# Latents ahead of angles, inverse roots by logarithm and exponential, first attention's values for two blocks of queries in one product

## The chip, the cores and the metric

The kernel runs on one core of one Trainium2 chip. The metric is the time of one execution on the device in microseconds (us). Five engines run side by side, each through its own list of instructions: TensorE (PE in the profile; PEld is its weight loads), VectorE (DVE), ScalarE (ACT), GpSimd (POOL) and SyncE (SP, which here only issues transfers). They meet at semaphores: an instruction waits until a counter has reached a number. TensorE writes to PSUM banks, from which VectorE and ScalarE fetch.

## The reference

Two transformer blocks follow one another on 2048 tokens of width 1024, in float32. What this case touches:

```python
def rms_norm(x, g):                       # also rms_norm_2, layer_norm, layer_norm_2
    inv = lax.rsqrt(jnp.mean(xf * xf, axis=-1, keepdims=True) + RMS_EPS)
    return (xf * inv).astype(x.dtype) * g
...
cos, sin = rope_cos_sin(positions, x_q.dtype)
q = (rms_norm(x_q, q_norm_g) @ w_uq)          # 4 heads, 128 + 64 rotated
kv = (rms_norm(x_kv, kv_norm_g) @ w_ukv)      # keys 128 and values 128 per head
k_rope = apply_rope(k_rope_raw, cos, sin)
def attend(args):                             # for each block of 128 queries
    s = (qn . k_nope + qr . k_rope) * scale
    p = softmax(where(pq >= positions, s, neg))
    return einsum('bhqk,bkhd->bqhd', p, v)
...
x = layer_norm(alpha * x + mix, ln_g, ln_b)   # end of the first block
# second block: c_kv through rms_norm_2, sparse attention, hgrn2, layer_norm_2
```

## The kernel before

Features lie on the partitions and tokens along the free axis. The tokens go in G = 4 groups of TB = 512, and a group in BG = 4 blocks of P = 128 queries. One Python generator per stage lists the steps, and every engine walks the same list and does its part of each step, so the order of the list is the order on every engine. Results of TensorE go through a ring of 6 PSUM banks (`bank`), handed out in that order; two more banks, `o_acc`, hold sums of the first attention.

**The opening** (`first_pair_steps`, four groups): two tiles of the key-value latent (`kv`), the raw rotated keys (`krope`), the sum of squares (`kv_sq`), the next group's first `kv`, four tiles of keys (`k_nope`, L2415) and four of values (`v`, L2421). ScalarE takes the root into `std` (L1317), VectorE its reciprocal into `rstd` (L1721), and multiplies the latent `lat` by it (L1723). VectorE's list begins with the casts of the positions (L1713 to L1717) and with `rope_args`, the eleven instructions that make the angles of group 0; only then come the reciprocal and the latent. After them it turns the keys (`rotate_keys`). The product L2415 waits for L1723.

**The first attention** (`mla_units`, `mla_steps`): a unit is one block of queries and one head, 16 in a group, block after block. A unit has these parts: its *score* on TensorE (16 + 16 matmuls written in the program, L2497 and L2504, each sent as two instructions, into four banks of 32 queries by 2048 keys), the four evictions with mask and maximum on VectorE (L1862), the bias of the exponential (L1741 to L1747, small instructions), one piece of the mask of a later block (L1733), four exponentials on ScalarE (L1430), four transposes on VectorE (L1876) into the one buffer `turned_1`, which lies in `lat`, and the *value* product on TensorE (L2514: 16 matmuls in the program, 32 sent, stationary 128x128 values, moving 128 columns of `turned_1`). The list runs score 0, score 1, value 0, score 2, value 1, and so on: value u-1 stands behind score u. VectorE's list is strictly unit after unit: evictions, bias, mask, transposes of u, then evictions of u+1. After each block come a small sum (L2521), the inverse of the sums, its spread over the partitions (`share`, L2527), and the blend with the gate into `y_all` (L1894, L1898). After each group the output projection follows, and the next group's queries. While the first two groups' attention runs, GpSimd also adds up pairs of weights for the projections (L1174 to L1177).

**The norms**: `root` writes the root into `std`, and VectorE's `reciprocal` of 512 columns stands ahead of each multiplication: `normalise` for the layer norms, `inverse_query_root` for the queries, and the step `c_sq` in the second block, which stands behind the last `level` of the gated recurrence, with the chunks (`chunk`, `v2`) right after it. ScalarE's functions come in tables; an ACT_TABLE_LOAD stands where the next function needs another table.

The lines of the value step:

```python
pe.wait_ge(turned, PARTS * (unit_no(g, u) + 1))
for k in range(NB):
    ins = M(o_acc[i % 2][:, h * P:(h + 1) * P], val[:, k, h * P:(h + 1) * P], turned_1[:, k, :], ...)
ins.then_inc(pv_done, 1)
```

## Time and profile before

| | us |
|---|---|
| median of 3 runs | 3543.56 (3541.99 to 3544.79) |
| the profiled execution's own time | 3533.97 |
| its span, first to last instruction | 3532.0 |
| TensorE busy | 3319.1 (94%) |
| VectorE busy | 2066.5 (59%) |
| ScalarE busy | 1358.4 (38%) |
| GpSimd busy | 706.4 (20%) |
| the four first-attention stretches together | 634.81 |

TensorE's busy share is that of the matmul records; matmuls overlap, so a long record does not mean a long step: a step's length is read from the start of one group of records to the start of the next. The mean granted clock of TensorE is 0.969 of full speed. The chain of work that ended last is TensorE for 78% of the span, VectorE for 10%, ScalarE for 6% and "issue" for 5%.

### The profile page before, as it was taken

The numbers are of one execution on the slowest core, as the hardware profiler recorded it, in microseconds if no ns is written. First come the engines' busy times: TensorE is split into PE (matmuls) and PEld (weight loads), VectorE is DVE, ScalarE is ACT, GpSimd is POOL, SyncE is SP. The second block draws the span as 40 slices with busy tenths as digits, with TensorE's granted clock in tenths as the row PEclk, the third lists the DMA queues.
The fourth block names the chain that finished last, engine by engine and source line by source line (L and its number), as shares of the span: only waits on it lengthen the run. The fifth ranks groups of instructions, "written<-read, shape, count | busy, mean of one in ns | idle before, by whom it ended". The sixth has DMA issues, their size and how long they took to land.

```text
span 3532.0 us, 49781 instructions
## 1 busy us (share of the span) xinstructions
PE 3319.1 (94%) x18464; PEld 2044.8 (58%) x18464; DVE 2066.5 (59%) x4970; ACT 1358.4 (38%) x2595; POOL 706.4 (20%) x1093
## 2 busy tenths in 40 slices
PE   8999999999999999999989999899998898998887
PEld 3444577567656755745567455674555673545656
DVE  4417734773475457435563587835768635878653
ACT  2212312222222313132341465515775514786552
POOL 0016032112101210111121101312351111352011
PEclk9999999999999999989989999999999999998999
DMA  5226135304501420341204211041210041110004
GB/s 192 72 66 245 49 113 167 114 13 125 161 2 50 148 78 1 91 159 54 63 25 146 71 61 33 25 143 60 66 45 1 25 152 54 51 57 1 1 3 129
DMA packets 114159, 275.22 MB, mean 78 GB/s; under 512 B 11096, under 2 KB 12672, under 8 KB 111872
## 3 DMA queue, kind: packets, MB, share of 16 engines
q1 hardware_dynamic: 105584, 256.31, 22.8%
q10 hardware_dynamic: 8336, 15.74, 1.3%
q8 instruction: 148, 2.42, 0.3%
q14 instruction: 91, 0.75, 0.1%
HBM read 239.75 MB, written 32.26 MB: 77 GB/s over the span
## 4 chain that ended last, share of the span: by engine, by line
PE 78%; DVE 10%; ACT 6%; issue 5%; POOL 1%; DMA 0%; SPq 0%; ACTq 0%; DVEq 0%; POOLq 0%
PE bank L2342 24%; PE bank L2356 17%; PE o_acc L2514 6%; PE bank L2497 6%; PE bank L2744 3%; PE bank L2631 3%; PE bank L2504 3%; PE bank L2663 3%; PE bank L2756 2%; PE o_acc L2770 2%; PE bank L2593 1%; ACT prob_t L1485 1%; DVE tmp L2048 1%; PE bank L2415 1%; ACT index L1628 1%
## 5 line engine op out<-in xcount | busy, mean ns | idle before, releaser
L2342 PE MATMUL bank<-group_even,weights 128*128 128x512 f32 x1152 | 507.6, 598 | 11.2 <-DMA group_even<-in_x_t 5.8
L2342 PE MATMUL bank<-group_odd,weights 128*128 128x512 f32 x960 | 426.7, 600 | 6.2 <-ACT tmp L1471 6.2
L2342 PEld LDWEIGHTS bank<-group_even,weights 128*128 128x128 f32 x1152 | 218.4, 192 | 275.5 <-issue 275.3
L1430 ACT ACTIVATE probs<-probs,stat 128x512 f32<-128x512 f32 x256 | 181.7, 711 | 431.6 <-DVE stat L1747 431.6
L2342 PEld LDWEIGHTS bank<-group_odd,weights 128*128 128x128 f32 x960 | 181.9, 192 | 225.6 <-issue 225.2
L2514 PEld LDWEIGHTS o_acc<-lat,val 128*128 128x128 f32 x2048 | 242.2, 197 | 49.4 <-issue 41.4
L2514 PE MATMUL o_acc<-lat,val 128*128 128x128 f32 x2048 | 251.7, 283 | 12.9 <-DVE lat L1876 12.9
L2497 PE MATMUL bank<-k_nope,q_nope 128*32 128x512 f32 x2048 | 233.0, 595 | 0.0
L1862 DVE CUSTOM_DVE_ANT_0 probs<-bank,mask 128x512 f32<-128x512 f32 x256 | 161.4, 686 | 98.4 <-PE bank L2504 98.4
L2744 PE MATMUL bank<-kh,qa 64*128 64x512 f32 (+3 forms) x816 | 171.1, 501 | 16.0 <-DVE o_sb L2300 7.5
L1876 DVE STREAM_TRANSPOSE lat<-probs 128x512 f32<-128x512 f32 x256 | 168.8, 695 | 20.1 <-ACT probs L1430 20.0
L2356 PE MATMUL bank<-y_all,weights 128*128 128x256 f32 x768 | 172.4, 379 | 1.8 <-issue 1.8
L1619 ACT ACTIVATE prob_t<-bank 128x512 f32<-128x512 f32 (+3 forms) x240 | 116.6, 535 | 137.8 <-PE bank L2756 137.6
L2356 PEld LDWEIGHTS bank<-y_all,weights 128*128 128x128 f32 x768 | 145.6, 190 | 23.6 <-issue 4.1
L2770 PE MATMUL o_acc<-prob_t,v 128*64 128x128 f32 x1680 | 146.2, 282 | 10.7 <-ACT prob_t L1619 6.9
L2770 PEld LDWEIGHTS o_acc<-prob_t,v 128*64 128x64 f32 x1680 | 118.5, 139 | 56.7 <-issue 43.2
L2497 PEld LDWEIGHTS bank<-k_nope,q_nope 128*32 128x32 f32 x2048 | 60.0, 109 | 128.0 <-issue 118.2
L1144 POOL TENSOR_TENSOR y_all<-probs 128x512 f32<-128x512 f32 x32 | 33.4, 1045 | 492.5 <-DVE probs L1979 288.9
L2504 PE MATMUL bank<-k_rope,q_rope 64*32 64x512 f32 x2048 | 124.6, 595 | 0.0
L2744 PEld LDWEIGHTS bank<-kh,qa 64*128 64x128 f32 x816 | 79.2, 198 | 70.1 <-issue 38.7
L2048 DVE TENSOR_SCALAR_CACHE_REDUCE tmp<-index,mids 128x384 uint8<-128x384 f32 (+4 forms) x144 | 98.2, 719 | 11.1 <-POOL mids L1162 10.3
L2756 PE MATMUL bank<-ident,index 128*128 128x128 f32 x514 | 77.2, 292 | 23.7 <-ACT index L1628 21.6
(472 smaller groups left out, 6159.3 us busy)
## 6 DMA issues: line engine op xcount, KB each, us to landing
weights<-in_w_in SPq DMA_DIRECT2D x101, 512.0 KB, 3.6
weights<-w_sums SPq DMA_DIRECT2D x200, 256.0 KB, 3.3
weights<-in_w_out SPq DMA_DIRECT2D x96, 256.0 KB, 3.7
weights<-in_w_in_q SPq DMA_DIRECT2D x28, 512.0 KB, 3.6
weights<-in_w_in_q SPq DMA_DIRECT2D x54, 256.0 KB, 3.3
w_sums<-group_odd SPq DMA_DIRECT2D x10, 1024.0 KB, 4.6
weights<-in_w_i SPq DMA_DIRECT2D x20, 512.0 KB, 3.6
group_odd<-in_x_t SPq DMA_DIRECT2D x8, 1024.0 KB, 8.5
```

What stands on the lines that cost most here:

```text
L1430: A_(p, p, ACT.Exp, scale=QK_DIM ** -0.5, bias=stat[:, 16 + PARTS * (n % 2) + r:17 + PARTS * (n % 2) + r], accum_out=sums_1[:, i % 2, PART ...
L1862: drains(V.tensor_tensor_reduce(out=probs_1[n % 2][:, r * TB:(r + 1) * TB], in0=bank("score", i, h, r)[:], in1=mask[:, i % 2, r * TB:(r + ...
L1876: V.transpose(turned_1[:, :, r * QUAD:(r + 1) * QUAD], probs_1[n % 2][:, r * TB:(r + 1) * TB].rearrange("p (k q) -> p k q", k=NB)).then_in ...
L2048: V.tensor_scalar(tested_dve[:, b, 0:n], index_of(BG * g + b)[:, 0:n], mids[:, b, r:r + 1], 0.0, ALU.is_ge, ALU.add, accum_out=counts[:, b ...
L2342: ins = M(bank(*name)[:], ring[n % SLOTS][:, k * P:(k + 1) * P], rhs[:, k, :], start=(k == 0), stop=(k == chunks - 1))
L2356: ins = M(bank(*name)[:, 0:HALF], ring[n % SLOTS][:, at % 2 * TB + k * P:at % 2 * TB + (k + 1) * P], of[:, k, :], start=(OPENED_BY[m] == m ...
L2497: M(bank("score", i, h, r)[c * QUAD:(c + 1) * QUAD, :].rearrange("p (k n) -> p k n", n=QUAD), q_nope[:, h, b * P + r * QUAD:b * P + (r + 1 ...
L2504: ins = M(bank("score", i, h, r)[c * QUAD:(c + 1) * QUAD, :].rearrange("p (k n) -> p k n", n=QUAD), q_rope[half, h, at:at + QUAD], keys[:, ...
L2514: ins = M(o_acc[i % 2][:, h * P:(h + 1) * P], val[:, k, h * P:(h + 1) * P], turned_1[:, k, :], start=(h == 0 and k == 0), stop=(h == H1 - ...
L2744: ins = M(bank("s2", i, 2 * p + e, c)[:, at:at + end - first], qa[rows, p, (i % BG) * P:(i % BG + 1) * P], kh[rows, a, p, first:end], star ...
L2756: ins = nc.tensor.transpose(bank("p2_t", i, h, c)[:, (k % BG) * P:(k % BG + 1) * P], probs_of(g, u, e)[:, k * P:(k + 1) * P], ident[:])
L2770: ins = M(o_acc[i % 2][e * DH2:(e + 1) * DH2, p * P:(p + 1) * P], v2[:, k, h * DH2:(h + 1) * DH2], prob_slots[2 * (m % 2) + e][:, (k % BG) ...
```

## The change

Three parts.

1. **Opening.** VectorE now frees the bank of the raw keys into a view of `q_rope` (`raw_keys`), scales the latent, copies the keys out, and only then does the casts of positions (group 0), the angles and the rotation. ScalarE's sines stand behind the copies of the values. `pos_k` no longer has a buffer of its own: it lies in the upper half of the new buffer `turned_`, `lat` in the lower half, and for groups 1 to 3 of the queries 512 positions are loaded again into `o_sb` by a transfer that ScalarE issues after the group's last blend.
2. **Roots.** `root` is ln, then exp with scale -0.5, in `std`; all reciprocals of 512 columns go. In the second block the step `c_sq` stands one step earlier, ahead of the last filler, and the multiplication is a step of its own, `c_norm`, behind the last level. A dummy square root of one column stands ahead of the head roots.
3. **First attention.** Two neighbouring blocks with the same head are neighbouring units; their transposes fill the two halves of `turned_` (128 x 16 x 256), and one value product of 256 moving columns serves both. A round of `o_acc`, sums, share and blend is two heads by two blocks instead of four heads by one block. The masks of a block are made four at a time, in units 0, 7, 8 and 15 of a group.

```diff
 def mla_units(g):
-    return [(BG * g + b, h) for b in range(BG) for h in range(H1)]
+    return [(BG * g + 2 * pair + b, h) for pair in range(BG // 2) for h in range(H1) for b in range(2)]
 def mla_steps(g):
     for u, (i, h) in enumerate(units):
+        r = BG * g + u // ROUND
         yield ("score", u)
-        if u > 0:
-            if h == 0:
-                yield ("sums", i - 1)
-            if h == 1 and i % BG > 0:
-                yield from [("share", i - 1), ("blend", i - 1)]
-            yield ("value", u - 1)
+        if u > 0 and u % 2 == 0:
+            if u % ROUND == 0:
+                yield ("sums", r - 1)
+            if u % ROUND == 2 and u > ROUND:
+                yield from [("share", r - 1), ("blend", r - 1)]
+            yield ("value", u // 2 - 1)
         yield ("turn", u)
-    yield from [("sums", i), ("value", u), ("share", i), ("blend", i)]
+    yield from [("sums", r), ("value", u // 2), ("share", r), ("blend", r)]
...
     for lev in range(len(LEVELS) + 1):
+        if pair == 0 and lev == len(LEVELS):
+            yield ("c_sq", g)
         yield from fillers[lev]
         yield ("level", g, pair, lev)
     if pair == 0:
-        yield ("c_sq", g)
+        yield ("c_norm", g)
...
             def root(name, width, e, free=None):
-                drains(A_(std, bank(*name)[:], ACT.Sqrt, scale=1.0 / width, bias=eps[:, e:e + 1]), *name)
+                step(act, A_(std, bank(*name)[:], ACT.Ln, scale=1.0 / width, bias=eps[:, e:e + 1]))
+                drains(A_(std, std, ACT.Exp, scale=-0.5), *name)
...
             for g in range(G):
-                rope_args(g, g)
+                raw_keys(g)
                 wait_drained(dve, "kv_sq", g)
-                step(dve, V.reciprocal(rstd, std))
                 kv_lat = lat[:, 2 * (g % 2):2 * (g % 2) + 2, :]
-                V.tensor_tensor(kv_lat, kv_lat, wide(rstd, 2), ALU.mult).then_inc(k_normed, 1)
-                dve.wait_ge(rope_made, g + 1)
-                rotate_keys(g)
+                V.tensor_tensor(kv_lat, kv_lat, wide(std, 2), ALU.mult).then_inc(k_normed, 1)
                 for h in range(H1):
                     wait_tile(dve, "k_nope", g, h)
                     drains(V.tensor_copy(k_nope[:, h, g * TB:(g + 1) * TB], bank("k_nope", g, h)[:]), "k_nope", g, h)
+                if g == 0:
+                    positions()
+                rope_args(g, g)
+                dve.wait_ge(rope_made, g + 1)
+                rotate_keys(g)
...
                         bias_of(n)
-                        mask_of(i + 1, h)
+                        if u % (2 * ROUND) in (0, 2 * ROUND - 1):
+                            for r in range(PARTS):
+                                mask_of(i + 1, r)
                     elif kind == "turn":
-                        if n > 0:
-                            dve.wait_ge(pv_done, n)
+                        if u % 2 == 0 and n > 0:
+                            dve.wait_ge(pv_done, n // 2)
...
                     elif kind == "value":
-                        u = st[1]
+                        u = 2 * st[1] + 1
                         pe.wait_ge(turned, PARTS * (unit_no(g, u) + 1))
                         for k in range(NB):
-                            ins = M(o_acc[i % 2][:, h * P:(h + 1) * P], val[:, k, h * P:(h + 1) * P], turned_1[:, k, :],
+                            ins = M(o_acc[r % 2][:, e * 2 * P:(e + 1) * 2 * P], val[:, k, h * P:(h + 1) * P], turned_[:, k, :],
```

TensorE's list at the start of the first attention (L2497 and L2504 are a unit's score, L2514 the value product; in the changed kernel L2501, L2508 and L2519), before:

```order
L2497 MATMUL bank<-k_nope,q_nope 32x512 x16
L2504 MATMUL bank<-k_rope,q_rope 32x512 x16
L2497 MATMUL bank<-k_nope,q_nope 32x512 x16
L2504 MATMUL bank<-k_rope,q_rope 32x512 x16
L2514 MATMUL o_acc<-lat,val 128x128 x16
L2497 MATMUL bank<-k_nope,q_nope 32x512 x16
L2504 MATMUL bank<-k_rope,q_rope 32x512 x16
L2514 MATMUL o_acc<-lat,val 128x128 x16
```

And in the changed kernel:

```order
L2501 MATMUL bank<-k_nope,q_nope 32x512 x16
L2508 MATMUL bank<-k_rope,q_rope 32x512 x16
L2501 MATMUL bank<-k_nope,q_nope 32x512 x16
L2508 MATMUL bank<-k_rope,q_rope 32x512 x16
L2501 MATMUL bank<-k_nope,q_nope 32x512 x16
L2508 MATMUL bank<-k_rope,q_rope 32x512 x16
L2519 MATMUL o_acc<-turned,val 128x256 x16
L2501 MATMUL bank<-k_nope,q_nope 32x512 x16
L2508 MATMUL bank<-k_rope,q_rope 32x512 x16
```

Before, behind the transposes of unit u there stood score u+1 and, ahead of that, value u-1. Now value (0, 1) stands behind one score, that of unit 2, as every later value does; the value product that stood in between is gone.

VectorE's list in the same stretch before, from the end of unit 1's evictions to its transposes (L1741 to L1747 are the bias of the exponential, L1733 the mask):

```order
L1741 TENSOR_SCALAR stat<-stat 64x4 [waits drained3,drained4,drained2,drained1]
L1742 SCALAR_TENSOR_TENSOR stat<-stat 64x4 [waits dve_step]
L1744 COPY stat<-stat 32x4 [waits dve_step]
L1747 TENSOR_TENSOR stat<-stat 32x4 [waits dve_step]
L1747 TENSOR_TENSOR stat<-stat 32x4 x3
L1733 TENSOR_SCALAR mask<-prob_t,pos_q 128x512
L1876 STREAM_TRANSPOSE lat<-probs 128x16x32 [waits probs_made,pv_done,dve_step]
L1876 STREAM_TRANSPOSE lat<-probs 128x16x32 [waits probs_made] x3
```

And the same of unit 1 in the changed kernel, up to the first eviction of unit 2 (L1866, given as ISA):

```order
L1754 TENSOR_SCALAR stat<-stat 64x4 [waits drained3,drained4,drained2,drained1]
L1755 SCALAR_TENSOR_TENSOR stat<-stat 64x4 [waits dve_step]
L1757 COPY stat<-stat 32x4 [waits dve_step]
L1760 TENSOR_TENSOR stat<-stat 32x4 [waits dve_step]
L1760 TENSOR_TENSOR stat<-stat 32x4 x3
L1883 STREAM_TRANSPOSE turned<-probs 128x16x32 [waits probs_made] x4
L1866 ISA probs,stat<-bank,mask 128x512 [waits tile_ready]
```

The transposes of an odd unit now wait for the exponentials alone; those of an even unit wait for the value product that reads the buffer too (`pv_done`), as all did before. The evictions of a unit still stand behind the transposes of the unit ahead of it.

ScalarE's list in the opening (L1317 was the root; now L1313 is the logarithm and L1314 the exponential; L1295 are the sines), before:

```order
L1311 ACTIVATE lat<-bank,vec 128x512
L1317 ACT_TABLE_LOAD
L1317 ACTIVATE roots<-bank,eps 128x512
L1295 ACT_TABLE_LOAD
L1295 ACTIVATE turns<-turns 128x512
```

And in the changed kernel:

```order
L1307 ACTIVATE turned<-bank,vec 128x512
L1313 ACT_TABLE_LOAD
L1313 ACTIVATE roots<-bank,eps 128x512
L1314 ACT_TABLE_LOAD
L1314 ACTIVATE roots<-roots 128x512
```

Logarithm and exponential each have a table load of their own; the whole list has 118 table loads where it had 97. In the second block's step `c_sq` the root and its loads now stand ahead of the last filler's copy instead of behind it.

## Rows read from the trace of the kernel before

**Rows 1.** Page: busy us, share of the span, instructions.
```profile
PE 3319.1 (94%) x18464; PEld 2044.8 (58%) x18464; DVE 2066.5 (59%) x4970; ACT 1358.4 (38%) x2595; POOL 706.4 (20%) x1093
```

**Rows 2.** Windows, four attentions: us, busy PE, PEld, DVE, ACT, POOL, PEclk, DMA share, GB/s.
```profile
285.07:445.14 160.07, 152.88 (x1552) 84.96 (x1552) 125.02 (x339) 48.18 (x129) 47.92 (x36) 0.99 0.38 139
621.01:782.81 161.80, 155.56 (x1552) 87.75 (x1552) 120.07 (x335) 48.19 (x129) 17.71 (x12) 0.97 0.17 60
958.67:1114.23 155.56, 151.16 (x1552) 83.34 (x1552) 115.92 (x336) 48.19 (x129) 7.13 (x3) 1.00 0.01 1
1290.09:1447.47 157.38, 152.79 (x1552) 84.97 (x1552) 114.42 (x332) 46.91 (x128) 7.13 (x3) 0.99 0.00 1
```

**Rows 3.** Chain that ended last, two pieces: start us, us, what.
```profile
387.37 3.77 PE o_acc L2514 x32
...
446.14 48.35 PE bank L2356 x224
```

**Rows 4.** Timeline, group 0's last unit: start us, us, engine, line, what [idle before].
```profile
432.59 1.95 PE L2504 MATMUL bank<-k_rope,q_rope 64*32 64x512 f32 x32
433.72 0.69 DVE L1862 CUSTOM_DVE_ANT_0 probs<-bank,mask 128x512 f32<-128x512 f32 x1 [1.55 <-PE bank L2504]
...
437.71 0.48 DVE L1733 TENSOR_SCALAR mask<-prob_t,pos_q 128x512 bf16<-128x512 f32 x1
437.71 0.72 ACT L1430 ACTIVATE probs<-probs,stat 128x512 f32<-128x512 f32 x1 [6.29 <-DVE stat L1747]
...
438.66 2.73 DVE L1876 STREAM_TRANSPOSE lat<-probs 128x512 f32<-128x512 f32 x4 [0.46 <-ACT probs L1430]
...
441.44 3.84 PE L2514 MATMUL o_acc<-lat,val 128*128 128x128 f32 x32 [0.35 <-DVE lat L1876]
```

**Rows 5.** Timeline, starts of groups 0 and 1, and group 1's last value.
```profile
285.07 3.64 PE L2497 MATMUL bank<-k_nope,q_nope 128*32 128x512 f32 x32
...
290.52 3.64 PE L2497 MATMUL bank<-k_nope,q_nope 128*32 128x512 f32 x32
...
299.13 5.47 PE L2514 MATMUL o_acc<-lat,val 128*128 128x128 f32 x32 [3.10 <-DVE lat L1876]
...
304.70 2.49 DVE L1876 STREAM_TRANSPOSE lat<-probs 128x512 f32<-128x512 f32 x4 [1.08 <-ACT probs L1430]
...
635.47 6.59 PE L2514 MATMUL o_acc<-lat,val 128*128 128x128 f32 x32 [3.50 <-DVE lat L1876]
...
642.45 2.73 DVE L1876 STREAM_TRANSPOSE lat<-probs 128x512 f32<-128x512 f32 x4 [0.46 <-ACT probs L1430]
...
777.47 5.47 PE L2514 MATMUL o_acc<-lat,val 128*128 128x128 f32 x32 [0.35 <-DVE lat L1876]
```

**Rows 6.** Timeline of the opening: TensorE, then ScalarE's root, then VectorE.
```profile
27.13 7.03 PE L2342 MATMUL bank<-group_odd,weights 128*128 128x512 f32 x16
41.42 10.07 PE L2415 MATMUL bank<-lat,gate 128*128 128x512 f32 x16 [7.26 <-DVE lat L1723]
...
27.33 0.69 ACT L1317 ACTIVATE roots<-bank,eps 128x512 f32<-128x512 f32 x1 [2.88 <-PE bank L2390]
...
36.66 3.35 DVE L1721 RECIPROCAL roots<-roots 128x512 f32<-128x512 f32 x1
40.04 1.23 DVE L1723 TENSOR_TENSOR lat<-lat,roots 128x1024 f32<-128x1024 f32 x1
```

**Rows 7.** TensorE's waits (total us, times, longest), and its first `v2` product.
```profile
PE bank L2646 <- issue: 10.9, 4, 2.7
...
1672.30 2.05 PE L2646 MATMUL bank<-weights,index 128*128 128x512 f32 x2 [2.73 <-issue]
```

**Rows 8.** Timeline, second block, TensorE behind an index row beside a layer norm.
```profile
2416.62 8.60 PE L2342 MATMUL bank<-group_even,weights 128*128 128x512 f32 x16 [5.39 <-ACT tmp L1471]
```

**Rows 9.** Timeline of the tail: table load ahead of the last root, last multiplications.
```profile
3517.66 1.28 ACT L1317 ACT_TABLE_LOAD   x1 [4.53 <-PE bank L2438]
...
3523.06 4.90 DVE L2320 TENSOR_TENSOR group_odd<-group_odd,roots 128x512 f32<-128x512 f32 x8
```

141 lines of the change are left out of this document (66 added, 75 removed).

## The prediction

> **What bounds the kernel now.** First the page's busy times: TensorE is busy in 3319.1 of 3532.0 us [rows 1], so what is worth something is either less work on TensorE or one of its short waits. Then the four windows of the first attention, each from the start of its first score to the end of its last value product [rows 2]: 160.07, 161.80, 155.56 and 157.38 us, 634.81 in all. In the third VectorE is busy for 115.9 us and ScalarE for 48.2, so neither is short of time. But here latency counts: how long after its score a unit's transposes are done. The last unit of group 0 shows that chain without a delay [rows 4]. Its score ends at 432.59 + 1.95 = 434.54, its first eviction begins at 433.72, its exponentials at 437.71, its transposes end at 438.66 + 2.73 = 441.39, and its value product begins at 441.44. That is **6.90 us from the end of the score** to the value product, and 7.72 us from the first eviction. Before the change most of it is hidden: between the end of score u and value u TensorE does value u-1 and score u+1.
>
> **Value products.** A score is followed by the next at 290.52 - 285.07 = 5.45 us [rows 5]. A value product takes 3.77 us for 32 instructions of 128 columns, and instructions of 256 columns of the same stationary size follow one another at 48.35 / 224 = 0.216 us [rows 3]. So the new product takes 32 x 0.216 = 6.91 us where two took 7.54. That gains 0.63 a pair, 32 x 0.63 = 20 us in all.
>
> **The wait that the pairing brings.** Between the end of the odd unit's score and the value product of the pair there is now one score, 5.45 us, and the chain takes 6.90. The odd unit's chain is not held up from in front: the even unit's transposes start when the buffer comes free at the end of the last value product and last some 2.5 us, and the odd unit's tiles are ready only 433.72 - 434.54 + 5.45 = 4.6 us after it. So TensorE waits 6.90 - 5.45 = 1.45 us for each inner pair, and a pair takes 6.91 + 5.45 + 6.90 = 19.3 us. What queues behind the waiting product is everything on TensorE; nobody else has work meanwhile. The small sums and the share product fall into the wait, where they used to cost 3 to 4 us a group.
>
> **The start of a group.** Value (0, 1) needs unit 1, and VectorE takes unit 1's first eviction only after unit 0's transposes: 5.45 + 6.90 for unit 0, then 7.72 for unit 1, 20.1 us after the first score starts. Four masks instead of one stand ahead of unit 0's transposes. One takes 0.48 and hides behind the first exponential, which lets the transposes begin at 438.66 [rows 4]; four would end at about 439.7, and the transposes, then not paced by the exponentials, at about 442.2, 0.8 later. So the first product starts at 20.9. Then seven periods of 19.3 to the start of the last one: 156.0. The masks of units 7 and 15 delay odd chains by 0.8 each (unit 7 alone in the last group), which makes 157.6, and the product itself 6.9: 164.5 us, 163.7 in the last group.
>
> **The clock.** Behind waits of 3.10 and 3.50 us a value product took 5.47 and 6.59 us instead of 3.84, and 5.47 behind 2.39 + 0.35 in group 1 where the same wait in group 0 cost nothing [rows 4, 5]; the granted clock of these windows is 0.99 and 0.97 [rows 2]. After the change each group has two long waits: the first (20.9 less three scores, 4.5 us) and the last (6.90 + 0.8, no score in between). I take the mean of 1.63 and 2.75, 2.2 us, for each, 4.4 a group; the bounds are 0 and 2.75. Waits of 1.45 us I leave without a price (a wait of that size is nowhere in these rows followed by a long product).
>
> **GpSimd beside it.** In group 0 GpSimd is busy for 47.9 us, in group 1 for 17.7, later for 7.1 [rows 2], and there VectorE's chain is longer: unit 1's transposes end at 307.19 and 645.18 [rows 5], that is 22.1 and 24.2 us after the first score instead of 20.1. Such delays were half hidden; now they are not. I add 2.0 + 4.1, and for the three next odd units of group 0 1.0 each, 3.0 (half of what two units lost; bounds 0 and 6). The Trainium skill (SBUF — State Buffer, on the port pair that VectorE and GpSimd share) says that an instruction that meets the other's lock waits until it ends; the long chains of group 0 agree, and the sum does not change.
>
> Attention after: 3 x 168.9 + 168.1 + 9.1 = 683.9 us against 634.8: **+49 us**, bounds about +29 (no clock loss) and +62.
>
> **Opening.** TensorE ends its tiles at 34.16 and waits 7.26 us for the latent, and the 16 instructions of L2415 then take 10.07 us where 16 of the same size just took 7.03 [rows 6]. In the new order the latent needs: logarithm from 27.33 to 28.02, a table load of 1.28 [rows 9], exponential 0.69, multiplication 1.23: 31.3, ahead of 34.2. The wait and the slow start go: 7.26 + 3.04 = **10.3 us**. The casts and angles, which held VectorE until 36.66, now lie behind the keys and meet only the rotation of the keys, which nothing needs before the first attention, and the sines, which are due before the next latent. Groups 1 to 3 had no wait there.
>
> **Second block's c_sq.** TensorE waits 2.73 us four times, 10.9, for the scaled latent [rows 7]: the root, a reciprocal of 3.35 and a multiplication behind the last level. The root now runs beside the last filler (seven us of TensorE) and the reciprocal is gone; one short multiplication remains. The first product after the wait took 2.05 where two full-speed instructions of 512 columns take 1.02, and the small ones behind it also run slow: I take 1.7 us for each of the four. Against it, the next chunk then waits for VectorE's state: an estimate of 0.7, one multiplication of this size. That gives 4 x (2.73 + 1.7 - 0.7) = **15 us**, bounds 8 and 24.
>
> **Layer norms of the second block**, three of them: VectorE's reciprocal and multiplication stand ahead of additions that free an index tile; TensorE waits 5.39 us in the one shown [rows 8]. The reciprocal (3.35) goes, and ScalarE's root becomes longer by 1.28 + 0.69, ahead of the same relus: 1.4 us each, **4 us**, bounds 0 and 10. **Tail and middle:** the table load stood behind the last sum [rows 9], now the logarithm's is loaded in advance: 1.28 + 0.69 + 3.35 become 0.69 + 1.28 + 0.69, **2.7 us**; between the blocks one table load leaves the path, **1.3 us**. In the first block's queries all roots lie beside a TensorE that is never idle, and stay there: nothing. The reloaded positions (one transfer, one copy of 0.4 us) are due some 50 us later: nothing.
>
> Each root costs two table loads in the changed list. The Trainium skill (ScalarE: Activation LUTs, Table sets: the hidden batching unit) says that logarithm and exponential can come from one table set, with one load. By that rule the tail and the three layer norms would each be 1.28 us shorter, an estimate of 5 us less; the list of the changed kernel speaks against it, and the sum leaves it out.
>
> **Sum.** 49 - 10.3 - 15 - 4 - 2.7 - 1.3 = **+16 us**. The profiled execution, 3533.97 us, would become 3550. The median before is 3543.56, 9.6 us above the profiled one; the change adds to both, so I forecast 3560.
>
> **Rivals.**
> - *The gains and the losses cancel* (17%): the clock falls only at the last product of each group, as it mostly stayed up behind 2.7 us [rows 4], and VectorE, which is behind in the second block, gives back all of its 7 reciprocals there (7 x 3.35 = 23 instead of 19). The sum is 49 - 9 - 33 - 4 = +3: 3547 us.
> - *Faster* (10%): the four stretches behind c_sq. There the product behind the wait ran at half speed [rows 7], and if the slow clock and VectorE's lateness reach through all four chunks and into the head sums, removing wait and reciprocal gives back far more than the 3.7 us a group of my sum. At 10 us a group the sum is 49 - 10 - 40 - 4 - 4 = -9: 3534 us. It decides from 9.5 us a group on. For it: VectorE is the late engine there. Against it: the first slow product behind the wait lost only 1.0 us.
> - *The waits bring down the clock in every pair* (13%): 24 inner waits of 1.45 us, each followed by 1.63 us of slow work if the chip counts them like the long ones. 16 + 39 = +55; if half do, +35: 3579. For it: one wait of 2.7 us in two cost 1.6. Against it: TensorE is busy for 17.8 of 19.3 us.
>
> **Numbers.** The forecast holds with 60%, from 3550 to 3572. Differences below 0.2%, about 7 us, can't be told from none. Slower takes 58 of the forecast's 60% and the third rival, 0.71; within are its other 2 and the first rival, 0.19; faster is 0.10. The range that holds 8 times in 10 reaches from 3538 to 3582.
>
> **What would show it.** TensorE's waits list should have the value product for VectorE's transposes at about 32 times, 24 of them of 1.4 to 1.5 us, four near 4.5 to 8 and four near 7; the value product at 6.9 us; periods of 19.3 us; windows of 165 to 176 us per group. L2415's successor should show no wait and 7.03 us; the wait of L2646 should be gone; the reciprocals of 3.35 us are gone and 40 more activations and loads stand on ScalarE. The prediction is wrong if the transposes of an odd unit end sooner than 6.9 us after its score, if TensorE's gap per pair is below 0.6 us, or if the second block gives more than 33 us.

## The result and the profile after

| | before | after |
|---|---|---|
| median | 3542.77 us (4 runs, 3536.82 to 3544.79) | 3571.14 us (4 runs, 3564.55 to 3576.66) |
| the profiled execution: its time, its span | 3533.97, 3532.0 | 3564.55, 3562.6 |
| mean granted clock of TensorE | 0.969 | 0.965 |

The changed kernel is slower: ratio 1.0082, 95% interval 1.0061 to 1.0103, or +28.4 us between the medians; between the two profiled executions it is +30.6. The page of the changed kernel answers [rows 1]:

```profile
PE 3323.0 (93%) x17440; PEld 2010.3 (56%) x17440; DVE 2001.9 (56%) x4953; ACT 1398.6 (39%) x2644; POOL 707.5 (20%) x1093
...
PE 73%; DVE 14%; ACT 6%; issue 5%; POOL 1%; DMA 0%; ACTq 0%; DVEq 0%; POOLq 0%; SPq 0%
```

TensorE executes 1024 matmul instructions less and still isn't busy for a shorter time. VectorE's share of the chain that ended last went from 10% to 14%. Where the time went is seen in windows. Those of the four first attentions, as in [rows 2]:

```profile
274.33:457.62 183.29, 159.62 (x1296) 80.39 (x1296) 126.15 (x339) 46.89 (x128) 48.18 (x35) 0.93 0.32 120
633.36:809.38 176.02, 156.65 (x1296) 77.34 (x1296) 119.12 (x335) 46.88 (x128) 17.50 (x12) 0.94 0.15 54
985.11:1157.49 172.38, 155.18 (x1296) 77.20 (x1296) 115.33 (x335) 46.88 (x128) 7.11 (x3) 0.95 0.00 1
1333.22:1505.18 171.96, 155.66 (x1296) 77.59 (x1296) 113.78 (x331) 46.88 (x128) 7.11 (x3) 0.95 0.00 1
sum 703.65, PE 627.12 PEld 312.52 DVE 474.37 ACT 187.53 POOL 79.90; mean PE 156.78 PEld 78.13 DVE 118.59 ACT 46.88 POOL 19.98
```

The whole execution falls into four kinds of stretch:

| stretch | before | after | change | predicted |
|---|---|---|---|---|
| up to the first score | 285.07 | 274.33 | -10.7 | -10.3 |
| four first attentions | 634.81 | 703.65 | **+68.8** | +49 |
| the three stretches between them | 527.6 | 527.2 | -0.4 | 0 |
| from the last value product to the end | 2084.5 | 2057.4 | -27.1 | -23 |
| sum | 3532.0 | 3562.6 | +30.6 | +16 |

The windows of before end where the next product starts, those of after where the last value product ends, some 0.15 us later each; read alike, the stretches between do not change and the attentions lose 68.3 us. So it is the attention that lost more than forecast. TensorE's timeline shows how; start, duration, what, and in brackets the idle time before it. The first value product of group 0 with the third score's wait ahead of it and group 0's fifth value product; then, of group 2, the first (the view's window cuts its line: 11 of 32 instructions, 8.7 us in all), the fourth and the last, the latter two with the small sums ahead of them:

```profile
290.24 1.92 PE L2501 MATMUL bank<-k_nope,q_nope 128*32 128x512 f32 x16 [3.09 <-DVE stat L1866]
...
300.24 10.09 PE L2519 MATMUL o_acc<-turned,val 128*128 128x256 f32 x32 [6.20 <-DVE turned L1883]
...
388.54 7.14 PE L2519 MATMUL o_acc<-turned,val 128*128 128x256 f32 x32 [0.49 <-DVE turned L1883]
...
1006.18 4.16 PE L2519 MATMUL o_acc<-turned,val 128*128 128x256 f32 x11 [3.25 <-DVE turned L1883]
...
1065.59 0.40 PE L2526 MATMUL bank<-stat,same 128*128 128x16 f32 x2 [0.71 <-ACT probs L1428]
1067.24 8.86 PE L2519 MATMUL o_acc<-turned,val 128*128 128x256 f32 x32 [1.25 <-DVE turned L1883]
...
1146.40 0.61 PE L2526 MATMUL bank<-stat,same 128*128 128x16 f32 x2 [6.15 <-ACT probs L1428]
1148.05 9.44 PE L2519 MATMUL o_acc<-turned,val 128*128 128x256 f32 x32 [1.04 <-DVE turned L1883]
```

The product takes 7.1 us from its start to that of the next score when the clock is up (19 of the 32; its record ends some 0.05 us later), and the first, the fourth and the last one of a group, and the second of group 0, take 8.5 to 10. The granted clock shows why. Group 2's fourth product and its fifth, as windows (columns as in [rows 2]):

```profile
1067.24:1076.03 8.79, 8.79 (x32) 7.15 (x33) 6.35 (x21) 2.93 (x8) 0.00 (x0) 0.81 0.00 1
1088.55:1095.62 7.07, 7.07 (x32) 5.96 (x33) 4.74 (x17) 2.93 (x8) 1.78 (x1) 1.00 0.01 2
```

The slow one was granted 0.81 of full speed, the other 1.00. More than half of the waiting is not at the value product: the third score already waits for its banks (3.09 us in group 0), which VectorE frees only behind unit 0's transposes, and the sums in front of every second product wait for the exponentials. In TensorE's list of waits (total us, times, longest) three lines (the first two and the last of these) stand where before there were L2514's 12.9 and L2521's 9.6:

```profile
PE bank L2526 <- ACT probs L1428: 35.0, 16, 6.2
PE o_acc L2519 <- DVE turned L1883: 31.7, 30, 6.2
...
PE bank L2700 <- DVE state L2218: 10.6, 10, 2.3
PE bank L2501 <- DVE stat L1866: 9.6, 4, 4.1
```

That is 76.3 us in the attention against 22.5, and 44.6 of them are the sums (35.0) and the banks (9.6). L2700 is the second block's chunk, which waited 6.1 us before. The opening and the second block went as the change meant them to go:

```profile
26.85 7.03 PE L2346 MATMUL bank<-group_odd,weights 128*128 128x512 f32 x16
...
29.71 1.23 DVE L1733 TENSOR_TENSOR turned<-turned,roots 128x1024 f32<-128x1024 f32 x1 [3.16 <-ACT roots L1314]
...
33.72 7.03 PE L2419 MATMUL bank<-turned,gate 128*128 128x512 f32 x16
...
1724.08 1.02 PE L2651 MATMUL bank<-weights,index 128*128 128x512 f32 x2
...
2458.54 2.05 PE L2346 MATMUL bank<-group_even,weights 128*128 128x512 f32 x2 [3.65 <-ACT tmp L1472]
...
3551.67 1.28 ACT L1314 ACT_TABLE_LOAD   x1
3552.97 0.63 ACT L1314 ACTIVATE roots<-roots 128x512 f32<-128x512 f32 x1
```

The latent is ready at 30.94, 2.8 us before TensorE comes to it, and no wait stands ahead of L2419 [rows 6]; L2651 waits for nothing [rows 7]; the wait of [rows 8] is 3.65 instead of 5.39.

### The profile page after: what moved, and what is told of

Same layout as the page of the kernel before. It is cut to its first block, busy times and chain, and to the rows that moved or that the text cites. A ratio compares the mean times of both kernels' runs of the same rounds, so it can differ in the third digit from the quotient of the medians.

```text
span 3562.6 us, 47722 instructions
## 1 busy us (share of the span) xinstructions
PE 3323.0 (93%) x17440; PEld 2010.3 (56%) x17440; DVE 2001.9 (56%) x4953; ACT 1398.6 (39%) x2644; POOL 707.5 (20%) x1093
## 4 chain that ended last, share of the span: by engine, by line
PE 73%; DVE 14%; ACT 6%; issue 5%; POOL 1%; DMA 0%; ACTq 0%; DVEq 0%; POOLq 0%; SPq 0%
PE bank L2346 24%; PE bank L2360 17%; PE o_acc L2519 7%; PE bank L2749 3%; PE bank L2501 3%; PE bank L2636 3%; DVE turned L1883 3%; PE bank L2668 3%; PE bank L2761 2%; PE o_acc L2775 2%; DVE probs L1866 2%; ACT prob_t L1486 1%; PE bank L2598 1%; PE bank L2508 1%; ACT index L1627 1%
## 5 line engine op out<-in xcount | busy, mean ns | idle before, releaser
L2519 PE MATMUL o_acc<-turned,val 128*128 128x256 f32 x1024 | 255.7, 413 | 32.0 <-DVE turned L1883 31.7
L2519 PEld LDWEIGHTS o_acc<-turned,val 128*128 128x128 f32 x1024 | 210.8, 209 | 79.2 <-issue 25.9
L2501 PE MATMUL bank<-k_nope,q_nope 128*32 128x512 f32 x2048 | 234.9, 598 | 9.6 <-DVE stat L1866 9.6
L1883 DVE STREAM_TRANSPOSE turned<-probs 128x512 f32<-128x512 f32 x256 | 167.8, 692 | 95.9 <-PE o_acc L2519 73.5
L1866 DVE CUSTOM_DVE_ANT_0 probs<-bank,mask 128x512 f32<-128x512 f32 x256 | 160.5, 682 | 72.7 <-PE bank L2508 72.7
L2775 PE MATMUL o_acc<-prob_t,v 128*64 128x128 f32 x1680 | 146.3, 282 | 10.7 <-ACT prob_t L1618 6.9
L2501 PEld LDWEIGHTS bank<-k_nope,q_nope 128*32 128x32 f32 x2048 | 59.7, 109 | 165.0 <-issue 146.7
L2508 PE MATMUL bank<-k_rope,q_rope 64*32 64x512 f32 x2048 | 125.1, 597 | 0.0
L2056 DVE TENSOR_SCALAR_CACHE_REDUCE tmp<-index,mids 128x384 uint8<-128x384 f32 (+4 forms) x144 | 98.1, 718 | 11.3 <-POOL mids L1158 10.5
L1627 ACT ACTIVATE index<-index,stat 128x128 f32<-128x128 f32 (+15 forms) x72 | 75.5, 1049 | 59.7 <-DVE stat L2281 59.7
```

The costliest lines, as they stand in the source:

```text
L1627: A_(scores, scores, ACT.Exp, bias=stat[:, 8 + n % 8:9 + n % 8], accum_out=sums2[:, i % 2, 2 * p + e:2 * p + e + 1]).then_inc(probs2_made, 1)
L1866: drains(V.tensor_tensor_reduce(out=probs_1[n % 2][:, r * TB:(r + 1) * TB], in0=bank("score", i, h, r)[:], in1=mask[:, i % 2, r * TB:(r + ...
L1883: V.transpose(turned_[:, :, at:at + QUAD], probs_1[n % 2][:, r * TB:(r + 1) * TB].rearrange("p (k q) -> p k q", k=NB)).then_inc(turned, 1)
L2501: M(bank("score", i, h, r)[c * QUAD:(c + 1) * QUAD, :].rearrange("p (k n) -> p k n", n=QUAD), q_nope[:, h, b * P + r * QUAD:b * P + (r + 1 ...
L2508: ins = M(bank("score", i, h, r)[c * QUAD:(c + 1) * QUAD, :].rearrange("p (k n) -> p k n", n=QUAD), q_rope[half, h, at:at + QUAD], keys[:, ...
L2519: ins = M(o_acc[r % 2][:, e * 2 * P:(e + 1) * 2 * P], val[:, k, h * P:(h + 1) * P], turned_[:, k, :], start=(e == 0 and k == 0), stop=(e = ...
```

## The experiments

The theory: the loss lies in the four attention windows alone; there the odd unit's chain (score, evictions, exponentials, transposes) has only one score to hide behind, and idle time of TensorE costs a second time, in slow products behind it. Rivals: something else that came with the change (the reloaded positions, where the latent lies), TensorE's wider product itself, the buffer or the banks, GpSimd, or simply more work on VectorE.

**Units apart.** The changed kernel with its third part undone:

```diff
-    return [(BG * g + 2 * pair + b, h) for pair in range(BG // 2) for h in range(H1) for b in range(2)]
+    return [(BG * g + b, h) for b in range(BG) for h in range(H1)]
...
-            ins = M(o_acc[r % 2][:, e * 2 * P:(e + 1) * 2 * P], val[:, k, h * P:(h + 1) * P], turned_[:, k, :],
+            ins = M(o_acc[i % 2][:, h * P:(h + 1) * P], val[:, k, h * P:(h + 1) * P], turned_[:, k, 0:P],
```

> The changed kernel with its third part undone: one unit per block and head in the old order, one value product of 128 columns per unit, one mask per unit; the opening and the roots stay changed. Theory (the pairing alone loses, and it loses inside the four attention windows): the windows come back from 703.7 us to about 635, so 68.9 us of 3571 go and the median is near 3502; against the kernel before that is the 10.7 of the opening and the 27.1 of the second block and tail, 1.1% faster. Rival (the windows are long because of something that the other two parts brought into them, the reloaded positions or the place of lat, or because GpSimd's work moved): the windows stay well above 650 and the time above 3520.

Measured: 3507.12 us, ratio to the kernel before 0.9915 (0.9898 to 0.9931). Its four windows:

```profile
sum 636.68, PE 613.65 PEld 342.28 DVE 480.39 ACT 187.60 POOL 80.60; mean PE 153.41 PEld 85.57 DVE 120.10 ACT 46.90 POOL 20.15
```

The loss is the pairing's, 67 us of windows; the rest of the change leaves them within 2 us of the 634.81 of before. The time is 5 us above what was expected, mostly because the part behind the attention took 2065.6 us here instead of 2057.4, with the same code; more on that below.

**Angles first.** The kernel with the units apart, and in it the old order of the opening (in the changed kernel the added calls stand behind the copies of the keys; ScalarE's sines go back to their place behind the root as well):

```diff
+                if g == 0:
+                    positions()
+                rope_args(g, g)
                 raw_keys(g)
                 wait_drained(dve, "kv_sq", g)
...
+                dve.wait_ge(rope_made, g + 1)
+                rotate_keys(g)
```

> As the run before it (units apart), and with the order of the opening undone too: casts, angles and sines ahead of the latent in every group; only the roots by logarithm and exponential are left of the change. Theory: TensorE waits again for the first scaled latent. The old wait was 7.26 us with a reciprocal of 3.35 in its chain; the reciprocal is gone from VectorE's list, so the wait is 7.26 - 3.35 = about 3.9, with perhaps 1 to 3 of slow product behind it: 5 to 7 us slower than the run before it, near 3508. So the opening's 10.7 us are about 6 for the order and 4 for the root. Rival (the order alone brings it all): 10 to 11 us slower. Other rival (the root alone brings it): no difference.

Measured: 3516.56 us, ratio 0.9934 (0.9920 to 0.9949), 9 us above the run before it; in the profiles the first score starts 7.1 us later (281.28 against 274.20). The row is

```profile
38.90 8.80 PE L2415 MATMUL bank<-turned,gate 128*128 128x512 f32 x16 [3.71 <-DVE turned L1734]
```

A wait of 3.71 (3.9 expected) and a slow product of 8.80 instead of 7.03. So the opening loses 7.1 us, at the upper end of the 5 to 7 expected; the other 2 us of the medians lie in places with the same code (the part behind the attention took 2069.3 us here, 2065.6 there). Taken off in this sequence, two thirds of the opening's gain are the order, one third the missing reciprocal.

**Masks behind.** The four masks of units 7 and 15 behind their transposes:

```diff
-                        if u % (2 * ROUND) in (0, 2 * ROUND - 1):
+                        if u % (2 * ROUND) == 0:
...
+                        if u % (2 * ROUND) == 2 * ROUND - 1:     # behind the transposes
+                            for r in range(PARTS):
+                                mask_of(units[u][0] + 1, r)
```

> The changed kernel, except that the four masks of units 7 and 15 stand behind the unit's transposes instead of ahead of them. Theory (only the odd unit's chain counts, and a wait of 2.4 us brings down the clock where one of 1.5 doesn't): the fourth and the eighth value product start 0.85 us sooner each, and the fourth takes 7.1 instead of 8.8 us; 4 x (0.85 + 1.7) + 3 x 0.85 = 12.8 us less, 3558. Rival (the slow fourth product has another reason than the length of the wait, such as the sums ahead of it): 7 x 0.85 = 6 us less, 3565.

Measured: 3566.21 us, ratio 1.0076 (1.0061 to 1.0091). The fourth product of group 2, and the four windows:

```profile
1063.53 7.17 PE L2522 MATMUL o_acc<-turned,val 128*128 128x256 f32 x32 [0.35 <-DVE turned L1883]
```
```profile
sum 694.30, PE 621.30 PEld 307.83 DVE 480.20 ACT 187.54 POOL 80.69; mean PE 155.32 PEld 76.96 DVE 120.05 ACT 46.89 POOL 20.17
```

9.4 us of window go, 12.8 were expected and 6 by the rival. The fourth product is fast again in all four groups and both late starts come 0.9 us sooner. In groups 2 and 3 that makes 5.7 us of 6.0 expected; in groups 0 and 1 it makes 3.6 of 6.8, since other products turned slow there (group 1's first takes 9.95 us instead of 8.52). A mask ahead of an odd unit's transposes was a real price; the whole time moves too little for its interval to tell it from the changed kernel.

**Idle time filled.** Matmuls that nobody reads, in the bank of `o_acc` that is free, in front of the long waits:

```diff
+                def fill(r, count):
+                    for k in range(count):
+                        M(o_acc[(r + 1) % 2][:, 0:2 * P], val[:, k % NB, 0:P], k_nope[:, 0, 0:2 * P], start=True, stop=True, ...)
```

> The changed kernel with idle time of TensorE filled: matmuls whose result nobody reads (128x256, about 0.44 us each as written) in front of the waits that preceded a slow value product: 6, 8, 2, 2 in front of the third score's second half in groups 0 to 3; 13, 5, 5, 5 in front of the first value product; 6 in front of the second one of group 0; 4 in front of the sums ahead of the fourth; 15 in front of the sums ahead of the last. They end before the wait would, so nothing that is needed starts later. Theory (the long products are a lower granted clock after idle time): first, fourth and last value products take 7.1 us instead of 8.5 to 10, the granted clock of the windows rises from 0.93 to 0.95 to above 0.98, and 3.0 + 1.4 + 1.5 + 1.5 (first) + 2.7 (second of group 0) + 4 x 1.7 (fourth) + 2.5 + 2.3 + 2.4 + 2.8 (last) = 27 us go: 3544. Rival (the product is slow for itself, because its buffer was just written or its sums stand ahead): the windows stay at 704 us, or get longer by what the filling delays.

Measured: 3549.42 us, ratio 1.0037 (1.0024 to 1.0050). In group 2 the fourth product with the filling ahead of it, and the windows of group 2 and of all:

```profile
1051.79 1.99 PE L2496 MATMUL o_acc<-k_nope,val 128*128 128x256 f32 x8
...
1054.22 7.17 PE L2532 MATMUL o_acc<-turned,val 128*128 128x256 f32 x32 [0.31 <-DVE turned L1883]
```
```profile
973.68:1140.51 166.83, 160.98 (x1348) 82.82 (x1348) 115.35 (x335) 46.88 (x128) 7.11 (x3) 1.00 0.01 1
...
sum 680.75, PE 655.58 PEld 341.67 DVE 474.32 ACT 187.54 POOL 79.69; mean PE 163.89 PEld 85.42 DVE 118.58 ACT 46.89 POOL 19.92
```

This is the plainest run of the study: TensorE is given more work, nothing that is needed becomes ready sooner, and 22.9 us of window go (27 were expected). The granted clock is 0.99 to 1.00 instead of 0.93 to 0.95, and 31 of 32 value products take 7.0 to 7.1 us (one in group 0, behind a wait that wasn't filled, took 8.8). So 23 of the 68.8 us are slow clock behind idle time, and the rest, 46, is the waits themselves less what the wider product saves.

**Odd units later, even units later.** Two mask pieces written again between evictions and bias, of the odd units in one kernel, of the even ones in the other:

```diff
+                        if u % 2 == 1:          # in the other kernel: == 0
+                            mask_of(i, 0)
+                            mask_of(i, 1)
                         bias_of(n)
```

> The changed kernel with every odd unit's chain made longer: two mask pieces are written once more (same values, 0.48 us each) between the evictions of each odd unit and its bias. Theory (TensorE's place in the list leaves the odd unit's chain no slack): every value product starts 0.96 us later, 32 x 0.96 = 31 us. And since the inner waits become 2.4 us, the length behind which the fourth product was slow, the product behind each of them takes 1.7 us more: another 20 x 1.7 = 34. The four windows go from 703.7 to about 768 us. If a wait of 2.4 us is not what slows a product: 735. Rival (the wait is for the banks or for the buffer, and the odd chain isn't what ends last): under 710.

> The same two mask pieces, in the even units instead. Theory: an even unit is needed only together with the odd one behind it, and VectorE sits idle for some 2 us ahead of the odd unit's evictions, so inner pairs cost nothing; only the first pair of each group, where nothing stands ahead, starts 0.96 us later. Windows 703.7 + 4 x 0.96 = 707.5 us. Rival (VectorE's work as such sets the pace, whichever unit it belongs to): as for the odd units, 735 or more.

The odd one (3614.24 us): an inner product of group 2 with the sums ahead of it, and the windows:

```profile
1130.39 0.40 PE L2529 MATMUL bank<-stat,same 128*128 128x16 f32 x2 [1.76 <-ACT probs L1428]
1131.14 1.13 PE L2522 MATMUL o_acc<-turned,val 128*128 128x256 f32 x4 [0.35 <-DVE turned L1886]
```
```profile
sum 735.49, PE 624.88 PEld 309.48 DVE 507.48 ACT 187.78 POOL 80.89; mean PE 156.22 PEld 77.37 DVE 126.87 ACT 46.95 POOL 20.22
```

The even one (3570.17 us), with the fourth product of group 2:

```profile
1067.66 0.39 PE L2529 MATMUL bank<-stat,same 128*128 128x16 f32 x2 [0.70 <-ACT probs L1428]
1069.31 7.17 PE L2522 MATMUL o_acc<-turned,val 128*128 128x256 f32 x32 [1.25 <-DVE turned L1886]
```
```profile
sum 703.51, PE 620.95 PEld 306.70 DVE 510.96 ACT 187.50 POOL 80.76; mean PE 155.24 PEld 76.67 DVE 127.74 ACT 46.88 POOL 20.19
```

The same 31 us of extra VectorE work made the windows 31.8 us longer in the odd units and left their sum as it was in the even ones. The sums hold luck with the clock as well: the 32 products together took 4 us less in the odd run and 8 us less in the even one than in the changed kernel. The periods, from the start of one value product to that of the next, are cleaner. From the sixth product of group 2 to the seventh it is 19.61 us in the changed kernel, 19.61 with the even units late and 20.67 with the odd ones late. With the even units late only the first pair of a group starts later, by 1.05 us in groups 2 and 3 (0.96 expected). That settles which chain sets the pace, and it excludes VectorE's load as such. Half of the expectation for the odd units fell: TensorE is idle for 1.76 + 0.35 us ahead of the product shown, more than ahead of the changed kernel's fourth, and yet the inner products but the fourth still take 7.1 us (group 0's second, behind 3.8 us, aside). And the even run shows the very waits of the changed kernel's fourth product (0.70 and 1.25, there 0.71 and 1.25) with a fast product behind them, in three groups of four. So idle time of 2 us may bring down the clock, but doesn't always; what decides it beyond the length is not settled here.

**Without GpSimd's sums.** One column of one operation stays of each pair of weights:

```diff
-                    pair_of(pool, pool.tensor_tensor(c1, d1, c1, ALU.subtract))
-                    pair_of(pool, pool.tensor_tensor(d1, d2, d1, ALU.subtract))
-                    pair_of(pool, pool.tensor_tensor(d2, d2, c1, ALU.subtract))
-                    pool.tensor_tensor(c2, c2, d2, ALU.subtract).then_inc(pair_summed, 1)
+                    pool.tensor_tensor(c2[:, 0:1], c2[:, 0:1], d2[:, 0:1], ALU.subtract).then_inc(pair_summed, 1)
```

> The changed kernel with GpSimd's sums of weight pairs left out during the first two groups' attention (of four operations of 512 columns per pair one of one column stays, so the summed weights are not the reference's); the transfers that bring and store them stay. Theory (GpSimd's work lengthens VectorE's chains, by 7 us in group 0 and 4 in group 1, and with that costs 3 + 3 us of slow clock more in group 0): all four windows look like those of groups 2 and 3, 172 us each, 688 in all, 15 to 16 us less than 703.7. Rival (the transfers of the staged weights or the group's start are the cause): group 0 stays above 180.

Measured: 3561.29 us; the windows:

```profile
274.66:447.41 172.75, 155.71 (x1296) 77.51 (x1296) 117.20 (x340) 46.88 (x128) 8.62 (x11) 0.95 0.36 121
...
sum 689.92, PE 620.20 PEld 308.45 DVE 463.65 ACT 187.53 POOL 30.58; mean PE 155.05 PEld 77.11 DVE 115.91 ACT 46.88 POOL 7.64
```

All four windows are 172 to 173 us now, 13.7 us less in sum (15 to 16 expected), while the transfers are as busy as before (0.36 in group 0). VectorE's own busy time in group 0 falls from 126.15 to 117.20 us for the same instructions, but not every kind gives some back. Copies of the bias and transposes in this window, first in the changed kernel, then without the sums (busy us, mean ns of one):

```profile
L1883 DVE STREAM_TRANSPOSE turned<-probs 128x512 f32<-128x512 f32 x64 | 41.9, 692 | 25.1 <-PE o_acc L2519 19.7 <-ACT probs L1428 5.3
L1757 DVE COPY stat<-stat 32x4 f32<-32x4 f32 x16 | 5.6, 348 | 0.6
```
```profile
L1880 DVE STREAM_TRANSPOSE turned<-probs 128x512 f32<-128x512 f32 x64 | 41.9, 692 | 23.3 <-PE o_acc L2516 18.0 <-ACT probs L1425 5.3
L1754 DVE COPY stat<-stat 32x4 f32<-32x4 f32 x16 | 2.5, 157 | 0.6
```

The small instructions of the bias together fall from 25.5 to 17.4 us and the masks from 10.6 to 9.7, while transposes and evictions take the same to 0.1 us: GpSimd lengthens the step between the evictions and the exponentials, which lies in the chain. The Trainium skill (SBUF — State Buffer, SBUF: two separate sides, on the port pair that the two engines share) says that of a GpSimd instruction and a VectorE one that needs this pair the later waits until the other has ended. The trace agrees as far as it goes: some kinds of VectorE's instructions became shorter, others did not change, and TensorE's window lost 10.5 us.

**The square behind the level.** `c_sq` at its old place, with the new roots:

```diff
-        if pair == 0 and lev == len(LEVELS):
-            yield ("c_sq", g)
...
     if pair == 0:
+        yield ("c_sq", g)
         yield ("c_norm", g)
```

> The changed kernel with the step of the scaled latent's square put back behind the last level (root by logarithm and exponential, no reciprocal, its multiplication right behind it). Theory (where the step stands makes the difference, the missing reciprocal only part of it): before, root 0.69 + load 1.28 + reciprocal 3.35 stood in the chain and TensorE waited 2.73; now the chain has two loads and two activations, 2 x 1.28 + 2 x 0.69 = 3.94 us, 1.4 less, so the wait is about 1.4 us four times, with a little slow work behind each, and the second block is 6 to 10 us longer than the changed kernel's. Rival (the removed reciprocal is what counts): no wait ahead of the first product of scaled latents and no difference.

Measured: 3580.04 us, and 2074.1 us behind the attention, 16.7 more than in the changed kernel's profile. In the first of the four stretches:

```profile
1723.50 0.71 PE L2706 MATMUL bank<-sel,prob_t 128*128 128x128 f32 x4 [1.22 <-ACT prob_t L1581]
```

The wait is back, 1.2 us in each group (1.4 expected), not ahead of the scaled latent but of the chunk's product, since ScalarE's copy for it now queues behind the root. Followed from landmark to landmark the four stretches lose 1.3 to 2.6 us each, 7 to 9 in all, as expected; the rest of the 16.7 lies in places with the same code. The total by itself shows nothing: one of the other kernels, with the step ahead of the filler, took 2074.2 us there too.

**The chain cut short.** Exponentials and transposes of the odd units over a quarter of their columns:

```diff
-                            p = probs_1[n % 2][:, r * TB:(r + 1) * TB]
+                            p = probs_1[n % 2][:, r * TB:r * TB + (TB if u % 2 == 0 else P)]
...
+                            most = NB if u % 2 == 0 else NB // 4
-                            V.transpose(turned_[:, :, at:at + QUAD], ...)
+                            V.transpose(turned_[:, 0:most, at:at + QUAD], ...)
```

> The changed kernel with the odd units' chain cut short: their exponentials and transposes take only the first 128 of the 512 columns of each piece (and the exponential's argument is a constant), so the attention's result isn't the reference's; every instruction, its place and all of TensorE's work stay. Theory (the cost of the pairing is the latency of the odd unit's chain and the clock that the waits bring down, nothing else): the chain is about 4.7 us from the score's end instead of 6.97, less than the 5.45 of the score that stands in between, so the inner waits vanish, periods go from 19.5 to 7.1 + 2 x 5.45 = 18.0 us, and a group takes about 19 + 7 x 18.0 + 7.1 and 1 to 4 of slow products = 153 to 156: with 5 to 10 more for GpSimd in the first two, 620 to 632 us for the four windows, a little under the 634.8 of the kernel before, and some 3490 in all. Rival (the wider product or its buffer, read by TensorE while VectorE evicts, costs by itself): periods stay above 18.8 and the windows above 660.

Measured: 3516.68 us; the sixth product of group 2 with the sums ahead of it, no idle time before either, and the windows:

```profile
1067.47 0.40 PE L2528 MATMUL bank<-stat,same 128*128 128x16 f32 x2
1067.72 7.15 PE L2521 MATMUL o_acc<-turned,val 128*128 128x256 f32 x32
```
```profile
sum 646.50, PE 604.91 PEld 299.30 DVE 426.31 ACT 146.53 POOL 80.13; mean PE 151.23 PEld 74.82 DVE 106.58 ACT 36.63 POOL 20.03
```

The short chain gives back 57 of the 68.8 us. Some 20 of the 57 are products at a higher clock: the 32 take 235.6 us together instead of 255.7. The edit also takes 48 us of work from VectorE and 41 from ScalarE; that load of this size costs nothing where it isn't in the odd chain is what the even run shows. The wider product by itself does not keep the windows above 660, as the rival had it. The expected 620 to 632 was too low, and so was some 3490 for the whole: without waits the sums and the share product stand on TensorE's path again (periods of 18.2 to 18.9 us instead of 18.0), and the last product of every group is still slow (8.8 to 9.4 us), behind 4.87 us of idle time ahead of its sums. Even so shortened, the pairing doesn't beat the 634.8 us of single units.

**The best version.** The kernel with the units apart, and idle time filled as above, 6 matmuls ahead of the first value product of groups 0 and 1 and 5 ahead of each group's last sums:

```diff
+                        fill(i, 6 if u == 0 and g < 2 else 0)
                         pe.wait_ge(turned, PARTS * (unit_no(g, u) + 1))
...
+                        fill(i, 5 if i % BG == BG - 1 else 0)
                         pe.wait_ge(probs_made, PARTS * H1 * (i + 1))
```

> The version with the units apart (3507.1 us), with idle time of TensorE filled at the places where a slow value product followed a wait: 6 matmuls of 128x256 that nobody reads in front of the first value product of groups 0 and 1, and 5 in front of the last sums of each group. Theory (idle time lowers the granted clock, and filled time doesn't): the first products of groups 0 and 1 take 3.8 instead of 5.4 and 6.0 us, the last ones of groups 1 to 3 3.7 instead of 5.0 to 5.3; 1.6 + 2.2 + 1.5 + 1.6 + 1.3 = 8 us less, near 3499, 1.1% faster than the kernel before. Rival (the waits of 2 to 3 us are short enough that most of it is chance, and the filling costs as much as it brings): 3504 to 3510.

Measured: 3499.38 us against 3543.75 of the kernel before beside it, ratio 0.9878 (0.9861 to 0.9894).

```profile
1093.31 2.32 PE L2492 MATMUL o_acc<-k_nope,val 128*128 128x256 f32 x10
...
1096.61 3.84 PE L2522 MATMUL o_acc<-turned,val 128*128 128x128 f32 x32 [0.35 <-DVE turned L1879]
```
```profile
sum 629.50, PE 619.90 PEld 345.18 DVE 478.21 ACT 187.63 POOL 80.07; mean PE 154.97 PEld 86.29 DVE 119.55 ACT 46.91 POOL 20.02
```

All 64 value products take 3.7 to 3.8 us, the clock is 1.00 in all four windows, and 7.2 of the expected 8 us go. This is the fastest kernel of the study, 1.2% faster than before.

## Why the prediction was right, and where not

The sign, the mechanism and its place were right; the size was not: +16 was forecast between profiled executions and +30.6 came, and the attention's +68.8 lies outside the bounds of +29 to +62 that the prediction gave it. The median of 3571 lies 11 us above the forecast of 3560, just inside the range of 3550 to 3572. That it lies inside is luck: +30.6 on top of the median of 3543.56, the way the forecast was made, is 3574. Point by point:

- **The wait of 1.45 us for each inner pair, period 19.3:** right. The gap was 1.5 us (part of it taken by the sums or the share product, as foreseen), the period 19.5, the chain 6.90 to 7.00 where [rows 4] gave 6.90. The first product of groups 2 and 3 starts 21.1 us after the first score where 20.9 was worked out, in spite of the third score's wait for banks, which the prediction had not seen: that wait only takes its part of the same time. The runs with later odd and even units show the mechanism itself.
- **The clock (4.4 us a group, 17.6 in all):** the step that failed most, mis-sized. Slow products cost 26.5 us: 7.3 at the four first products, 2.7 at group 0's second, 6.8 at the fourth ones, 9.6 at the last. The fourth had no price at all, though the sum knew of the 0.8 us that unit 7's masks add to its wait; in the changed kernel a gap of 1.5 us between a score and its product was free in every group and one of 2.4 in none. For the first and last products the mean of 2.2 was near (2.1). The filled run gave 22.9 of the 26.5 back.
- **The product itself:** 6.91 us from instructions of 0.216 [rows 3], measured 7.10: 6.1 us over 32 products. The saving of a pair is 0.44 us, 14 in all, instead of 20.
- **GpSimd (9.1 us):** 10.6 us of late starts, 6.8 in group 0 and 3.8 in group 1 where 5.0 and 4.1 were put in the sum, and in group 0 slow products behind them as well; its window is 183.3 us, above the 176 that were foreseen at most. The run without the sums gave 13.7 back, clock included.
- **Together** 8.9 (clock) + 6.1 (product) + 1.5 (GpSimd) + a rest of 3.3 (starts 0.2 us later, chains up to 0.1 us longer) = 19.8, the difference between 683.9 and 703.65.
- **Opening (10.3):** right, 10.7.
- **Second block and tail (23):** 27.1 between the two profiles, but differently made up. The four c_sq stretches gave about 11 instead of 15: they start 2.7 us earlier and the products behind run at full speed, but then the chunks wait for VectorE's state (6.1 to 10.6 us) and the head sums for ScalarE. The three layer norms gave 12 instead of 4 (waits of 5.39 and 6.21 became 3.65 and 2.82, and the slow products behind them became shorter), the tail 2.6 as worked out, the path between the blocks 3.2 instead of 1.3; 2 us came back in other places. With the same code behind the attention, nine other kernels took 2063.1 to 2074.2 us there, 2067 in the mean, so the 2057.4 of this profile was probably a lucky draw; against the one profile of before the mean gain is 17 us, and since that profile is itself 9 us under its median, the gain may be up to 26. Between the blocks and in the second one, a single execution says a term only to some 5 us.
- **The two loads per root:** the trace shows both (3546.34 to 3553.60 is load, logarithm, load, exponential, with the first load ahead of the sum). The Trainium skill (ScalarE: Activation LUTs, Table sets: the hidden batching unit) has both functions in one set, with one load for the two; here the trace has two loads for the two functions, and one of 1.28 us still stands in the tail.
- **The rivals:** "cancel" and "faster" fell with the attention. "The clock falls in every pair" fell too: inner products behind 1.5 us took 7.07 to 7.11 in all groups, and it cost instead at places with longer waits.

## What to carry to other kernels

Ahead of giving up a step that stands between a product and the one that feeds it, work out the latency from the end of the feeding product to its last consumer and set it against what is left in between: here 0.44 us saved in each pair was paid with 1.5 us of gap in it and with a long wait at both ends of every group. Give each long idle stretch of TensorE a second price, for the slow work behind it (here 2.2 to 2.7 us behind each of the four 6.15 us waits, 1.7 behind the four of 0.7 and 1.25 us), and where it can't be removed, matmuls that nobody reads are a cheap remedy. Where two units share a product, only the later one is urgent: whatever stands in its chain and could stand behind it (here four masks) belongs there.

## What the hardware showed that was not expected

- Useless work made the kernel faster: 26 to 44 extra matmuls per group, 11 to 19 us of TensorE's work, and 22.9 us less in the four windows.
- The same wait, 0.70 and 1.25 us with a small product in between, was followed by a product of 8.86 us in all groups of the changed kernel and of 7.17 in three of four groups of a kernel that differed only elsewhere. In the run without GpSimd's sums even 3.19 and 3.25 us ahead of group 1's first product had a fast one (7.07) behind them. Behind waits of this size the loss is not a fixed price, and no run here shows what decides it; at the last product (6.15 us ahead of its sums in the changed kernel) it came in all 24 groups of the six paired kernels without filling and with the full chain.
- GpSimd's work lengthened VectorE's smallest instructions: with 40 us less of it in a window, VectorE's same instructions took 8.95 us less, nearly all of it in instructions of 4 columns (a copy took 157 ns instead of 348), and none in transposes and evictions of 512 columns.
